# Up projection of a streaming encoder: where the convolution, the gating and the next step's row norms stand in the queues

## What was changed

It has four parts. (1) On VectorE the convolution of chunk c is put ahead of the gating of chunk c - 1, and on ScalarE the copy of chunk c ahead of the gelu of chunk c - 1. (2) The next step's row norms are put at chunks 3, 7, 11, 15, ahead of a gating instead of behind one, and their transposes and copies at chunks 6, 10, 14, 18; before, norms were at 3, 8, 13, 18 and transposes at 6, 11, 16, 21. (3) In step 0 the statistics of step 1's rows are taken apart: four squares at chunks 1, 3, 5, 7, then all four ln and exp together at chunk 7; norms at 9, 12, 15, 18 and transposes at 12, 15, 18, 20. (4) For that, step 1's rows are loaded early, one after the other into one buffer, and loaded again ahead of their norms; the loads stand at other places in the sync engine's queue.

```diff
@@ -326,11 +326,15 @@
 
     def early_rows(n, i):
 
-        s = i % 3
+        s = i % 3 if n > 1 else 0
         return wk[:, 2 * s:2 * s + 2, :].rearrange("p a c -> p (a c)")
 
     def s_early(n, i):
-        if i == 3:
+        if n == 1:
+            if i:
+                sp.wait_ge("ssq", norm_no[("mix", n, i - 1)])
+            sp.wait_ge("m", n - 1, 6)
+        elif i == 3:
             sp.wait_ge("ssq", norm_no[("mix", n, 0)])
         elif i == 0:
             sp.wait_ge("xn", norm_no[("mix", n - 1, 3)])
@@ -344,15 +348,17 @@
         k = ahead_no[(n, i)]
         if i:
             sp.wait_ge("xn", norm_no[("mix", n, i - 1)])
+        elif n == 1:
+            sp.wait_ge("ssq", norm_no[("mix", n, 3)])
         sp.wait_ge("m", n - 1, 6)
         c0, tsz = tiles(n)[i]
         src = xp[n // 4, (n % 4) * TS + c0:(n % 4) * TS + c0 + tsz, :] if prompt(n) else xs[i, :, :]
         sp.e.dma_start(out=x_rows("mix", n, i)[0:tsz, :], in_=src).then_inc(*v.up_dma("ahead%d" % (k % 3), ("xin", "mix", n, i)))
 
-    def a_stats(kind, n, i, tsz):
+    def a_squares(kind, n, i, tsz):
         u = norm_no[(kind, n, i)]
         r = stat[0:tsz, u % 32:u % 32 + 1]
-        early = kind == "mix" and n > 1
+        early = kind == "mix" and n > 0
         rows = early_rows(n, i) if early else x_rows(kind, n, i)
         if early:
             act.wait_ge("xearly", n, i)
@@ -362,14 +368,22 @@
             act.wait_ge("res1", n, i, 1)
         else:
             act.wait_ge("res2", n, i, 1)
-        for w in [norm_no[("mix", n - 1, len(tiles(n - 1)) - 1)]] if early else tr_before(u):
+        for w in [norm_no[("mix", n - 1, 3) if n > 1 else ("ffn", 0, 3)]] if early else tr_before(u):
             act.wait_ge("tr", w)
         act.e.activation(out=xn[0:tsz, u % 2, :], in_=rows[0:tsz, :], func=AF.Square, scale=1.0 / 32.0,
                          accum_out=r).then_inc(*v.up("a_stat", ("ssq", u)))
+
+    def a_rstd(kind, n, i, tsz):
+        u = norm_no[(kind, n, i)]
+        r = stat[0:tsz, u % 32:u % 32 + 1]
         act.wait_ge("ssq", u)
         act.e.activation(out=r, in_=r, func=AF.Ln, bias=EPS, scale=1.0).then_inc(*v.up("a_stat", ("lnq", u)))
         act.wait_ge("lnq", u)
         act.e.activation(out=r, in_=r, func=AF.Exp, scale=-0.5).then_inc(*v.up("a_stat", ("rstd", u)))
+
+    def a_stats(kind, n, i, tsz):
+        a_squares(kind, n, i, tsz)
+        a_rstd(kind, n, i, tsz)
 
     def hrows(kind):
         return hF if kind == "ffn" else hT
@@ -1447,12 +1461,13 @@
                 if kind == "ug" and cc % 2:
                     t_slot_done(n, ("up", cc // 2))
 
-    def next_tile(n, c, after):
-
-        i = (c - after) // 5
-        return [(i, *tiles(n + 1)[i])] if n < SAMPLE and (c - after) % 5 == 0 and 0 <= i < len(tiles(n + 1)) else []
-
-    N_STATS, N_ROWS, N_TURN = 2, 3, 6
+    def next_tile(n, c, places):
+
+        return [(i, *tiles(n + 1)[i]) for i in range(len(tiles(n + 1))) if places[i] == c] if n < SAMPLE else []
+
+    SQUARES_0 = (1, 3, 5, 7)
+    rows_at = lambda n: (3, 7, 11, 15) if n else (9, 12, 15, 18)
+    turns_at = lambda n: (6, 10, 14, 18) if n else (12, 15, 18, 20)
 
     def t_ffn(n):
         c = ntok(n)
@@ -1472,7 +1487,7 @@
             t_wait_hT("ffn", n)
             t_up(n, pairs, 0, c)
         for cc in range(3, NFF):
-            for i, c0, tsz in next_tile(n, cc, N_TURN):
+            for i, c0, tsz in next_tile(n, cc, turns_at(n)):
                 t_norm("mix", n + 1, i, tsz)
             t_up(n, [("ua", cc), ("ug", cc)], 0, c)
 
@@ -1512,24 +1527,29 @@
             if i:
                 a_hT("ffn", n, i - 1, *tiles(n)[i - 1])
         a_hT("ffn", n, len(tiles(n)) - 1, *tiles(n)[-1])
-        for c in range(NFF):
-            key, s = ("ua", n, c), c % 3
-            for i, c0, tsz in next_tile(n, c, N_TURN):
-                a_hT("mix", n + 1, i, c0, tsz)
-            act.wait_ge("full", key)
-            if c >= 3:
-                act.wait_ge("conv", n, c - 3)
-                act.wait_ge("hist", n, c - 3)
-            elif n:
-                act.wait_ge("conv", n - 1, NFF - 3 + (c - (NFF % 3)) % 3)
-                act.wait_ge("hist", n - 1, NFF - 1)
-            if n == 0:
-                for i, c0, tsz in next_tile(n, c, N_STATS):
-                    a_stats("mix", 1, i, tsz)
-            act.e.activation(out=rows_a(n, s, 2), in_=by_seq(n, bank(key)[:, 0:ntok(n)]), func=AF.Copy).then_inc(*v.up("a_up", ("a", n, c), freed(key)))
-            act.wait_ge("conv", n, c)
-            r = wk[:, 3 + c % 3, 0:ntok(n)]
-            act.e.activation(out=r, in_=r, func=AF.Gelu_apprx_tanh).then_inc(*v.up("a_gelu", ("gelu", n, c)))
+        for c in range(NFF + 1):
+            if c < NFF:
+                key, s = ("ua", n, c), c % 3
+                for i, c0, tsz in next_tile(n, c, turns_at(n)):
+                    a_hT("mix", n + 1, i, c0, tsz)
+                act.wait_ge("full", key)
+                if c >= 3:
+                    act.wait_ge("conv", n, c - 3)
+                    act.wait_ge("hist", n, c - 3)
+                elif n:
+                    act.wait_ge("conv", n - 1, NFF - 3 + (c - (NFF % 3)) % 3)
+                    act.wait_ge("hist", n - 1, NFF - 1)
+                act.e.activation(out=rows_a(n, s, 2), in_=by_seq(n, bank(key)[:, 0:ntok(n)]), func=AF.Copy).then_inc(*v.up("a_up", ("a", n, c), freed(key)))
+                if n == 0:
+                    for i, c0, tsz in next_tile(n, c, SQUARES_0):
+                        a_squares("mix", 1, i, tsz)
+            if c:
+                act.wait_ge("conv", n, c - 1)
+                r = wk[:, 3 + (c - 1) % 3, 0:ntok(n)]
+                act.e.activation(out=r, in_=r, func=AF.Gelu_apprx_tanh).then_inc(*v.up("a_gelu", ("gelu", n, c - 1)))
+            if n == 0 and c == SQUARES_0[3]:
+                for i, (c0, tsz) in enumerate(tiles(1)):
+                    a_rstd("mix", 1, i, tsz)
 
     def a_cs(n):
         for hb in range(seqs(n)):
@@ -1546,31 +1566,39 @@
             act.e.dma_start(out=dst, in_=stg[0:NFF, s % 3, 0:256].rearrange("c (j p) -> c j p", j=2)
                             ).then_inc(*v.up_dma("stored%d" % (s % 3), ("stored", s)))
 
+    def d_conv(n, c):
+        s = c % 3
+        dve.wait_ge("a", n, c)
+        dve.wait_ge("head", n, c)
+        if c < 3:
+            dve.wait_ge("m", n, 7)
+        r = by_seq(n, wk[:, 3 + c % 3, 0:ntok(n)])
+        dve.e.tensor_scalar(out=r, in0=rows_a(n, s, 2), scalar1=wc[:, c, 2:3], scalar2=bc[:, c:c + 1],
+                            op0=ALU.mult, op1=ALU.add).then_inc(*v.up("d_conv", ("conv0", n, c)))
+        dve.wait_ge("conv0", n, c)
+        dve.e.scalar_tensor_tensor(out=r, in0=rows_a(n, s, 1), scalar=wc[:, c, 1:2], in1=r,
+                                   op0=ALU.mult, op1=ALU.add).then_inc(*v.up("d_conv", ("conv1", n, c)))
+        dve.wait_ge("conv1", n, c)
+        dve.e.scalar_tensor_tensor(out=r, in0=rows_a(n, s, 0), scalar=wc[:, c, 0:1], in1=r,
+                                   op0=ALU.mult, op1=ALU.add).then_inc(*v.up("d_conv", ("conv", n, c)))
+
+    def d_gate(n, c):
+        key = ("ug", n, c)
+        dve.wait_ge("gelu", n, c)
+        dve.wait_ge("full", key)
+        dve.e.tensor_tensor(out=U[:, c, 0:ntok(n)], in0=bank(key)[:, 0:ntok(n)], in1=wk[:, 3 + c % 3, 0:ntok(n)], op=ALU.mult
+                            ).then_inc(*v.up("d_ffn", ("ffn", n, c), freed(key)))
+
     def d_ffn(n):
-        for c in range(NFF):
-            s = c % 3
-            for i, c0, tsz in next_tile(n, c, N_TURN):
-                d_hT("mix", n + 1, i, c0, tsz)
-            dve.wait_ge("a", n, c)
-            dve.wait_ge("head", n, c)
-            if c < 3:
-                dve.wait_ge("m", n, 7)
-            r = by_seq(n, wk[:, 3 + c % 3, 0:ntok(n)])
-            dve.e.tensor_scalar(out=r, in0=rows_a(n, s, 2), scalar1=wc[:, c, 2:3], scalar2=bc[:, c:c + 1],
-                                op0=ALU.mult, op1=ALU.add).then_inc(*v.up("d_conv", ("conv0", n, c)))
-            dve.wait_ge("conv0", n, c)
-            dve.e.scalar_tensor_tensor(out=r, in0=rows_a(n, s, 1), scalar=wc[:, c, 1:2], in1=r,
-                                       op0=ALU.mult, op1=ALU.add).then_inc(*v.up("d_conv", ("conv1", n, c)))
-            dve.wait_ge("conv1", n, c)
-            dve.e.scalar_tensor_tensor(out=r, in0=rows_a(n, s, 0), scalar=wc[:, c, 0:1], in1=r,
-                                       op0=ALU.mult, op1=ALU.add).then_inc(*v.up("d_conv", ("conv", n, c)))
-            key = ("ug", n, c)
-            dve.wait_ge("gelu", n, c)
-            dve.wait_ge("full", key)
-            dve.e.tensor_tensor(out=U[:, c, 0:ntok(n)], in0=bank(key)[:, 0:ntok(n)], in1=wk[:, 3 + c % 3, 0:ntok(n)], op=ALU.mult
-                                ).then_inc(*v.up("d_ffn", ("ffn", n, c), freed(key)))
-            for i, c0, tsz in next_tile(n, c, N_ROWS):
-                d_xn("mix", n + 1, i, tsz)
+        for c in range(NFF + 1):
+            if c < NFF:
```

(11 more changed lines are left out.)

## The computation

```python
def _rmsnorm(x, g):
    y = xf * lax.rsqrt(jnp.mean(xf * xf, axis=-1, keepdims=True) + EPS)
    return (y * g.astype(jnp.float32)).astype(x.dtype)

def _conv_ffn(h, prev, w_up, w_conv, b_conv, w_down):
    a, g = jnp.split(h @ w_up, 2, axis=-1)          # D_MODEL 1024 -> 2 x D_FF 2816
    ext = jnp.concatenate([prev.astype(a.dtype), a], axis=1)
    c = b_conv
    for j in range(CONV_W):                          # 3 taps along the tokens
        c = c + ext[:, j:j + T] * w_conv[j]
    y = (jax.nn.gelu(c) * g) @ w_down
```

## Baseline

| | before |
|---|---|
| time, median of 3 runs | 3283.28 us (3282.74 to 3373.23) |
| profiled execution | 3275.83 us |
| its span on the slowest core | 3274.8 us |
| TensorE matmuls busy | 2789.6 us, 85% |
| VectorE busy | 1506.0 us, 46% |
| ScalarE busy | 1257.2 us, 38% |
| mean granted TensorE clock of that core | 0.938 |
| step 0, stretch 328 to 455 us: TensorE / VectorE / ScalarE busy | 93.57 / 64.03 / 44.43 us of 127 |
| step 0, same stretch: granted clock, DMA share | 0.84, 0.67 |
| step 2, stretch 1065 to 1161 us: TensorE / VectorE / ScalarE busy | 82.84 / 61.82 / 27.46 us of 96 |
| step 2, same stretch: granted clock, DMA share | 0.96, 0.42 |
| first matmul of the projection behind step 0's / step 2's up stage | 455.62 / 1164.81 us |

### Profiler output for the unedited kernel

The page is one execution under the profiler, slowest core; times in us unless marked ns, Lnnn a source line. Parts: engine busy times, 40 slices in busy tenths (PEclk is TensorE's granted clock), DMA queues, the critical chain, the costliest instruction groups (busy, mean ns, idle before and its releaser), DMA issues.

```text
span 3274.8 us, 52595 instructions; the slowest of 8 cores (3240.7 to 3274.8 us)
## 1 busy us (share of the span) xinstructions
PE 2789.6 (85%) x17260; PEld 1400.6 (43%) x17260; DVE 1506.0 (46%) x2904; ACT 1257.2 (38%) x2252; POOL 474.7 (14%) x913
## 2 busy tenths in 40 slices
PE   3678789978999889988888899989998899896666
PEld 1333334443444445443434344434444454443554
DVE  1252445536354634546354645373546445462334
ACT  2242334422553246432333254324533365322732
POOL 1002100211003000120012001200030001220710
PEclk8869899999999999999999999999999999997978
DMA  9648764577315432353425332543154323678976
GB/s 247 135 104 185 149 192 112 161 188 206 132 66 185 153 138 86 109 183 128 154 103 185 131 129 94 193 152 125 61 198 142 128 75 105 196 183 223 146 163 207
DMA packets 133409, 487.37 MB, mean 149 GB/s; under 512 B 51244, under 2 KB 61788, under 8 KB 91484
## 3 DMA queue, kind: packets, MB, share of 16 engines
q1 hardware_dynamic: 53440, 355.69, 31.6%
q0 software_dynamic: 63712, 91.01, 17.0%
q10 hardware_dynamic: 15996, 37.32, 3.1%
HBM read 471.07 MB, written 83.45 MB: 169 GB/s over the span
## 4 chain that ended last, share of the span: by engine, by line
PE 53%; DVE 20%; DMA 10%; issue 8%; ACT 7%; POOL 1%; DVEq 1%; ACTq 0%; POOLq 0%; SPq 0%
PE ps L442 20%; PE ps L450 7%; PE ps L803 7%; PE ps L888 4%; DVE s_wk L1562 4%; DVE s_wk L1565 4%; PE ps L1443 3%; DMA s_ring<-wslots 3%; PE ps L867 3%; DVE s_wk L1559 3%; PE ps L805 2%; ACT s_wk L1532 2%; PE ps L1500 2%; DVE s_xn L393 2%; PE ps L807 2%
## 5 line engine op out<-in xcount | busy, mean ns | idle before, releaser
L1443 PE MATMUL ps<-s_Q,s_ring 128*128 128x512 bf16 (+2 forms) x3552 | 681.8, 355 | 51.4 <-DVE s_Q L400 28.5
L442 PE MATMUL ps<-s_hT,s_ring 128*128 128x512 bf16 (+1 forms) x2816 | 595.1, 373 | 76.7 <-DMA s_ring<-wscr 31.2
L1443 PEld LDWEIGHTS ps<-s_Q,s_ring 128*128 128x128 bf16 x3552 | 346.4, 102 | 368.4 <-issue 93.1
L442 PEld LDWEIGHTS ps<-s_hT,s_ring 128*128 128x128 bf16 x2816 | 272.1, 102 | 386.2 <-issue 112.4
L943 ACT ACTIVATE s_pT<-ps,s_biasB 128x1024 bf16<-128x1024 f32 (+1 forms) x320 | 278.7, 904 | 161.6 <-PE ps L867 161.2
L1532 ACT ACTIVATE s_wk<-s_wk 128x512 f32<-128x512 f32 (+1 forms) x198 | 117.6, 594 | 511.0 <-DVE s_wk L1565 510.9
L1385 DVE TENSOR_TENSOR s_wk<-ps,s_wk 128x512 f32<-128x512 f32 (+1 forms) x216 | 138.8, 647 | 354.0 <-PE ps L442 326.9
L803 PE MATMUL ps<-s_ring,s_U 128*128 128x512 bf16 x1136 | 277.9, 387 | 26.0 <-DVE s_xt L822 17.5
L1372 ACT ACTIVATE s_wk<-ps,s_bg 128x512 f32<-128x512 f32 (+1 forms) x216 | 139.1, 652 | 348.7 <-PE ps L442 341.7
L936 ACT ACTIVATE s_pT<-ps 128x1024 bf16<-128x1024 f32 (+3 forms) x256 | 180.7, 743 | 189.8 <-PE ps L867 164.5
L1570 DVE TENSOR_TENSOR s_U<-ps,s_wk 128x512 bf16<-128x512 f32 (+1 forms) x198 | 128.1, 647 | 187.6 <-ACT s_wk L1532 177.7
(11 more groups left out here) (167 smaller groups left out, 3214.3 us busy)
## 6 DMA issues: line engine op xcount, KB each, us to landing
s_ring<-wscr SPq DMA_DIRECT2D x186, 1024.0 KB, 5.3
s_ring<-wscr SPq DMA_DIRECT2D x62, 1152.0 KB, 5.9
s_ring<-wslots POOLq DMA_DIRECT2D x32, 1024.0 KB, 11.2
wscr<-s_ring SPq DMA_DIRECT2D x26, 1024.0 KB, 4.9
s_wk<-xp SPq DMA_DIRECT2D x52, 512.0 KB, 5.9
s_xt<-xp POOLq DMA_DIRECT2D x32, 512.0 KB, 5.3
y_p<-s_xt ACTq DMA_DIRECT2D x32, 512.0 KB, 4.6
s_ring<-wscr SPq DMA_DIRECT2D x16, 768.0 KB, 4.2
```

What stands on the lines that cost most here:

```text
L442: m = pe.e.matmul(bk[:, 0:ncols], lhsT=wv[0:kpart, k, c0:c0 + 128], rhs=rhs(k), start=(k == 0), stop=(k == K - 1))
L1443: m = pe.e.matmul(bank(key)[:, c0:c1], lhsT=wv[:, k, (cc % 2) * 128:(cc % 2 + 1) * 128], rhs=hF[:, k, c0:c1], start=(k == 0), stop=(k == K ...
```

## Measured

Change in run time: -4.5%.

The time fell from 3283.28 us to 3135.92 us; the ratio is 0.9549, 95% interval 0.952 to 0.9579. The profiled execution took 3130.91 us, its span is 3129.9 us. The forecast was 3185 us in 3155 to 3222: the direction was right, the gain half as large again as forecast and outside the range.

A forecast was written before the change was run, and what follows sets the result against it. TensorE was to set the pace in steps 1 to 6, about 74 us against 90.1. Gains of 72 us (steps 2 to 6), 8 (step 1), 18 (step 0) and 0 (step 7) made about 98: 3185 us, range 3155 to 3222.

The forecast's parts named there:

- That TensorE would set the pace: Up stage of steps 1 to 6: VectorE needs about 70 us, TensorE about 74, where it now takes 90.1.
- the transposes' waits: Up stage: each transpose waits in TensorE's queue for a row norm; 2.88 us idle before one, 4.15 at the last turn.
- four chunks ahead of use: Up stage: the change puts row norms ahead of the gating and four chunks before their transposes need them.
- the sizes of the sum: Whole kernel: gains of 72 us in steps 2 to 6, 8 in step 1, 18 in step 0, about 98 us.
- Steps 2 to 6: Up stages of these steps: 16 us gained in each, 80 together, of which 72 are counted.
- small stalls that stay: Steps 2 to 6: the allowance for which only 72 of the 80 us of gain are counted.
- Step 7: Step 7's stage: it turns only two short tiles, so a gain of 0 is counted.
- Between the stages: Projection behind each stage: it is TensorE's work, so the stages' gain should reach the end, about 98 us.
- Step 1: Step 1's stage: it still casts weights, so a gain of 8 us is counted.
- Step 0: Step 0's stage, 114 us from 341.4 to 455.6: a gain of 18 us is counted.
- The reason given for step 0: Step 0: fewer waits for table and row loads give 18 us; nine casts of 9.3 us bound it at 84 to 90.
- The strongest way to the other side: No gain of 2%: attention's waits or late weight loads take back half of each step's gain, 3235 us; within 2%: 0.12.

## Afterwards

### Why the prediction was wrong in size and right in direction

**The main cause.** In the kernel before, VectorE's queue held, chunk after chunk, convolution, wait for the gelu, gating: 3.75 us a chunk with 0.89 us of it idle, plus four row norms of 1.28 us, against 3.46 us of TensorE's matmuls. TensorE met this lag at the transposes, whose norms stood in VectorE's late queue: 11.1 us of waits in step 2, and 4.15 more for the last copy into hT. TensorE's waits for row norms from 1077 to 1164 us of the kernel before (us in total, times, longest):

```profile
PE ps L314 <- DVE s_xn L393: 11.1, 4, 4.0
```

With the gelu taken off VectorE's way (written aside, and behind the next chunk's copy on ScalarE), and VectorE's order and every norm place left as they were, the stages of steps 2 to 6 fell from 99.0 to 80.5 us and the kernel took 3146.58 us, 0.9573 of the kernel before. With the new order but the old places in steps 1 to 7 it took 3145.94 us. The whole change gave 80.9 us a stage and 3135.92 us, 0.9549. Opening that cycle is thus nearly all of the gain.

A part of it came by the clock. In step 2 of the kernel before the granted clock fell to 0.50 behind or in TensorE's waits of 2.50, 3.98 and 4.15 us, and each time the same matmuls took 1.5 to 1.7 us longer; the first two of these lie in the stage. The stage was 99.0 us in that trace and 79.9 in the changed kernel's: 15.2 of the 19.1 us are waits, and about 3.1, an estimate from those matmuls, are the lower clock.

**That TensorE would set the pace: right.** The forecast was 2.9 us a chunk on VectorE and 74 us in step 2 from 1074.70, where the last 48 half-width matmuls stand, to the next projection, in place of 90.1. It became 72.6 us, with TensorE not waiting once after its start. The Trainium skill, "TensorE: Matmul & The Clock Gate", section "Architectural detail: the array is 16× 32×32, not 1× 128×128", calls VectorE's and ScalarE's queues strict FIFO. The trace of before agrees: ScalarE's copy of the next chunk was done at 1154.78 us, and its convolution began at 1156.27, behind the gating and the norm that stood ahead of it.

**That the transposes' waits were a trouble of their own ("worse"): wrong as a cause.** They were the same lag seen from TensorE. With the old places and the new order, the transposes at chunks 16 and 21 of step 2 started without a wait. With the old order on both engines and all the rest as changed the kernel took 3187.85 us, a ratio of 0.973 to the kernel before. So places, loads and step 0's new statistics are worth 2.7% together without the order, while the places of steps 1 to 7 are worth 0.5% on top of it. The parts of the change cover the same waiting time and don't add up. The forecast also put the norms four chunks ahead of use; the change has them at 3, 7, 11, 15 for transposes at 6, 10, 14, 18, three chunks ahead as before.

**The step that failed: the sizes of the sum.** It had 98 us of gain for the whole kernel; the median spans of the cores fell by 146.7. What it left out altogether was the lower clock around TensorE's long waits, steps 7 and 8, and the time between the stages:

- Steps 2 to 6: 16 us each were worked out and 14.4 counted, "for small stalls that stay". The stages gained 18.1 each, 90.4 in all against 72. No stall stayed, and a group of transposes holds TensorE's chunks up by 0.44 us, where up to 1.0 was charged. In step 2's traces the rest lies mainly ahead of the stretch that was counted: there the first 24 half-width matmuls of step 2's stage took 4.45 us, most of it at the lower clock, where in the changed kernel's trace the same 24 took 2.78.
- Step 7: 0 was counted, since it turns only two short tiles. It gained 7.1 us. VectorE's cycle is longer than TensorE's chunk with or without norms, and in the trace of before TensorE waited there too, 3.98 and 1.63 us at the two transposes.
- Step 8, the sample step: left out of the sum. It has the same cycle with 128 columns, and its stage fell from 42.8 to 35.4 us. With the order alone put back it was 43.0.
- Between the stages: 0 was counted. There 14.0 us came, less 3.7 by which step 0's stage began later. Most of it, 10.7 us, is in the first 32 matmuls of the projections behind steps 1 to 6, which start within 8.4 to 9.4 us before and 6.91 in the changed kernel (medians of the cores). In step 2's trace they had no further wait, and eight of them ran at the lower clock after the wait of 4.15 us.
- Step 1: 8 counted, 10.9 came, or 7.5 in the medians of each core's own lengths. Step 0: 18 counted, 20.6 came.

**The reason given for step 0: at most a small part.** Fewer table loads and row loads were to give it. From 320 to 450 us the changed kernel has 4 table loads of 1.28 us where with step 0 put back there are 9. Yet with step 0 put back the kernel took 3131.27 us, the same within the measurement. The changed kernel's row loads of 9 to 16 us, two for each tile, stand on the way to the end. Step 0 took 124.8 us before, 108.6 with the new order and the old step 0, and 104.2 with both. With the old order and the new step 0 it took 109.3, so either one alone gives 15 to 16 of the 20.6 us. But 8.8 of those came from the norms standing ahead of the gating: with them behind it again, it was 118.1. That leaves 6.7 us for statistics, loads and places without the new order and 4.4 with it, and no run splits them. Nor does a run show whether the weight casts bound step 0 at the forecast's 84 to 90 us.

**The strongest way to the other side,** that attention or weight loads take half of the gain back, didn't happen. The stretches between the stages got 14.0 us shorter in sum.

### What to carry to other kernels

When two in-order engines hand a tile back and forth (copy, convolve, gelu, gate), follow the loop through both queues and compare its period with the engine that ought to set the pace; taking the next tile's work ahead on VectorE alone gave next to nothing here (3183.37 us, against 3187.85 with the old order on both engines and 3135.92 with the new one on both; ScalarE alone was not run). A wait in front of another engine may be the lag of this loop: count every stage that has the loop, with its small and last ones, look at the granted clock behind each long wait, and don't add the gains of two parts that use the same idle time. If the wait can't be removed, work that is due anyway fits in it: a norm of 1.28 us cost 0.22 there.

### What the runs showed of the hardware

The granted clock fell to 0.50, the level of 1.2 GHz, around TensorE's long waits and came back to 1.00, the level of 2.4 GHz, while it worked. In step 2 of the kernel before TensorE was idle for 3.98 us ahead of the transposes at 1094.44; the clock was 0.50 from 1094 to 1097 us. It was 0.50 again from 1166 to 1169, just behind the wait of 4.15 us, and stayed at 1.00 through the waits of 1.55, 2.67 and 2.88 us between. Matmuls of 512 columns started 0.427 us apart at the lower level and 0.216 at the upper:

```profile
1094.44 1.01 PE L314 MATMUL ps<-s_ident,s_xn 128*128 128x128 bf16 x8 [3.98 <-DVE s_xn L393]
...
1095.25 10.95 PE L1443 MATMUL ps<-s_Q,s_ring 128*128 128x512 bf16 x45
...
1164.81 8.75 PE L442 MATMUL ps<-s_hT,s_ring 128*128 128x512 bf16 x32 [4.15 <-DVE s_hT L400]
```

The same 8 transposes took 0.61 us and the same 32 matmuls 7.07 at 1.00. Of the changed kernel's 40 stages (steps 2 to 6 on eight cores), 15 had no time at the lower level and took 79.9 us; 25 had 3.3 to 3.4 us of it and took 81.4 to 81.5. The wait of 2.50 us ahead of a stage is there in both kernels, so this part of the lower clock did not go with the change. In the mean a stage had 10.3 us at the lower level before and 2.1 after. In step 2's stage the mean clock rose from 0.97 to 1.00, TensorE's busy time for the same matmuls (the counts differ by one) fell from 82.8 to 78.8 us, and that of its weight loads only from 42.8 to 41.9:

```profile
1066.00:1165.00 99.00, 82.82 (x449) 42.82 (x447) 63.93 (x93) 28.17 (x47) 7.13 (x43) 0.97 0.43 149
```

```profile
1041.00:1121.00 80.00, 78.82 (x448) 41.85 (x449) 62.81 (x92) 28.68 (x47) 11.88 (x43) 1.00 0.55 177
```

(Stretch and its length in us; busy us and count of TensorE, its weight loads, VectorE, ScalarE, GpSimd; granted clock, DMA share, GB/s; first before, then after.) The Trainium skill, "Perfetto Trace Analysis", section "Identifying the Most-Contended Engine", says that matmul busy time is not a good measure of how near TensorE is to its limit, and to use the FLOPs' share of the peak and the weight loads' busy share instead. These rows agree in part: matmuls at the lower clock count as busy for longer, so up to 4.0 of the 82.8 us before were no work. But the two shares rose nearly alike, from 84% to 99% and from 43% to 52%.

GpSimd's small copies of two columns got longer as VectorE's queue closed up, from 190 to 252 ns in the mean over the kernel, though their work is the same; nothing here tests why, and nothing waited for them in the long steps.
